# Earlier homes for expert loads, constant products in TensorE's gaps, permuted unit rows, and a last stretch in column pieces

## The chip, the cores and the metric

One core of one Trainium2 chip runs the whole layer as one program. The metric is the device time of one execution in microseconds. Before the change it is 576.29 us, the median of 3 runs (576.2 to 576.31).

## The reference, cut to what matters

One decoder layer over 256 tokens of width 1024, all in float32:

```python
m = MixerBlock(x)                         # gated DeltaNet, stick-breaking attention, RG-LRU; gated merge; @ w_out
x = layer_norm(ALPHA * x + m, ln1_g, ln1_b)
f = GroupedMoE(x)                         # 16 experts, the best of 4 groups, then 2 experts in it
x = layer_norm(ALPHA * x + f, ln2_g, ln2_b)

# GroupedMoE
scores = softmax(x @ w_router);  sel = scores + b_router
g_idx  = argmax over groups of (sum of the group's two best sel)
e_idx  = the two best sel in that group;  gate = scores[e_idx] / sum
h = silu(x @ w1[e]) * (x @ w3[e]);  y = sum over e of (h * gate) @ w2[e]
```

`w1` and `w3` are 16 x 1024 x 512, `w2` is 16 x 512 x 1024: 96 MB of expert weights in all.

## The kernel before

The kernel is written by hand: one program for each engine, ordered by semaphores. SP issues nearly all loads, in one fixed order. The tokens stand on 128 partitions in two chunks (c = 0, 1).

The mixer comes first. Its dense weights arrive in units of 1 MB. ScalarE rounds a unit to a high part and GpSimd subtracts that for the low part, so that TensorE can form the product in three passes (`split_hi`, `split_lo`). The last four units are those of `w_out` (`OUT0` to `OUT0 + 3`). The first two of them have homes of their own in the ring; VectorE splits the second. The mix runs over `kh` (two halves of the depth), c and n (two halves of the columns), into banks 6, 7, 0, 1.

Then comes the first norm. `mixed` adds the residual and takes statistics, `inv_std` on ScalarE and `norm_terms` make the factors, and `normalise` writes the unit rows `xhat` from `x1`. `xhat_hi` (ScalarE) and `xhat_lo` (VectorE) split them into `x1h` and `x1l`, which stand feature by feature, grouped by remainder modulo 8, and so read `xhat` in steps of eight elements. The routing is a chain of small passes on VectorE; it ends with the mask (L1615). TensorE turns the mask into positions by four small products (L1178 to L1181). From these VectorE forms the first set of one-hot picks (`pick_set`), and TensorE gathers the tokens of four experts by products with it (L1193). VectorE then writes the seeds, ALPHA * x1 after the norm's gain and bias, into banks 0 to 3 (L1645, L1648), where the experts' results are added up. The norm's gain and bias rows are `ln_gb`.

The experts run in 8 pairs, two experts side by side in TensorE's columns (`two_experts`, L1208). Each weight matrix of an expert arrives in two halves of 1 MB; a pair takes 12 halves, and there are 96. They go in turn into 19 homes (`places`), made of ring halves and of tiles that are free by then. Half k goes into home k mod 19. The first 19 loads are issued one by one as soon as the last reader of the home is done; each later one waits for `used`, which TensorE raises behind every two halves it has read. Of the first 19, load 16 goes over `x1`, load 17 over `ln_gb` and load 18 over `xhat`; so 17 and 18 wait for the seeds. Behind the products of a pair ScalarE and VectorE split the result, and TensorE scatters it back to the token rows (L1233), one pair later; for the last pair, at the very end.

The last norm follows: statistics of both chunks (L1702, L1704), then for each chunk the centring times the gain (L1709) and a pass over all 1024 columns with the inverse deviation and the bias (L1713), all on VectorE, and one store of 512 KB per chunk.

## Time and profile before

| | |
|---|---|
| time, median of 3 runs | 576.29 us |
| time of the profiled execution | 575.45 us, of which its span is 573.7 |
| TensorE busy | 528.0 us (92%) |
| VectorE, ScalarE, GpSimd busy | 241.8, 218.9, 218.9 us |
| mean of the DMA engines | 258 GB/s over the span |

The busy shares are means over stages with different limits. The mixer ends at about 335 us, the experts' products run from 354.7 to 559.6 us, and the last norm and the stores take the rest. Which engine or transfer limits a stage is read from the slices, the waits and the chain that ended last. 1.75 us of the profiled execution lie outside its span.

### The profile page before, as it was taken

What the parts mean: (1) busy time and instruction counts of PE and PEld (TensorE: products, weight loads), DVE (VectorE), ACT (ScalarE), POOL (GpSimd) and SP (SyncE); (2) the same over time, 40 slices, a digit from 0 to 9 for tenths busy, and PEclk for the clock granted to TensorE, in tenths of its full rate; (3) what the DMA queues carried; (4) which work ended last, traced back from release to release, by engine and by line L of the source; (5) the groups of instructions that cost most, each with busy time, mean ns of one, the idle gap of its engine ahead of it and who ended that gap; (6) DMA issues with size and microseconds to landing.
All of it is one profiled execution on the core that took longest, in us unless ns stands there. A gap on an engine that the chain in (4) does not pass through costs nothing.

```text
span 573.7 us, 8366 instructions
## 1 busy us (share of the span) xinstructions
PE 528.0 (92%) x3413; PEld 389.9 (68%) x3413; DVE 241.8 (42%) x372; ACT 218.9 (38%) x266; POOL 218.9 (38%) x191
## 2 busy tenths in 40 slices
PE   4999999999999999999987957999999999999891
PEld 3999979999998998889986845334443543354230
DVE  3499526623221894254798477111220202021006
ACT  3353692443354756779973052011210201020002
POOL 7376797835436684557799500000000000000000
PEclk9999999999999999999998986999999999999996
DMA  8755643424242442432879659999999999999971
GB/s 238 228 176 140 182 132 112 147 77 144 75 132 89 147 147 79 142 122 100 294 269 403 280 217 367 422 422 421 421 421 421 421 419 423 420 420 423 420 316 73
DMA packets 55580, 147.79 MB, mean 258 GB/s; under 512 B 6269, under 2 KB 37110, under 8 KB 43254
## 3 DMA queue, kind: packets, MB, share of 16 engines
q1 hardware_dynamic: 54166, 145.94, 66.9%
q0 software_dynamic: 288, 1.05, 0.5%
q8 instruction: 27, 0.44, 0.3%
q10 hardware_dynamic: 1088, 0.26, 0.2%
q14 instruction: 11, 0.09, 0.0%
HBM read 146.19 MB, written 1.05 MB: 257 GB/s over the span
## 4 chain that ended last, share of the span: by engine, by line
PE 67%; POOL 5%; DMA 5%; DVE 4%; ACT 2%; issue 2%; SPq 0%; DVEq 0%; POOLq 0%; ACTq 0%
PE ps L1208 25%; PE ps L887 13%; PE ps L898 6%; DMA ring<-in_moe_w_dram 5%; POOL w_lo L566 4%; PE ps L1193 3%; PE ps L856 3%; PE ps L1233 2%; PE ps L1157 2%; PE ps L1017 2%; PE ps L1010 2%; PE ps L1165 1%; POOL out_lo L566 1%; ACT w_hi L599 1%; PE ps L1099 1%
## 5 line engine op out<-in xcount | busy, mean ns | idle before, releaser
L566 POOL TENSOR_TENSOR w_lo<-ring,w_hi 128x512 fp32r<-128x512 f32 x136 | 183.8, 1384 | 101.6 <-ACT w_hi L599 101.3
L887 PE MATMUL ps<-xh,w_hi 128*128 128x256 f32 x480 | 121.4, 292 | 6.1 <-ACT w_hi L599 4.1
L887 PE MATMUL ps<-xl,w_hi 128*128 128x256 f32 x480 | 117.7, 284 | 0.0
L887 PEld LDWEIGHTS ps<-xh,w_hi 128*128 128x128 f32 x480 | 92.6, 193 | 8.3 <-issue 4.9
L887 PEld LDWEIGHTS ps<-xl,w_hi 128*128 128x128 f32 x480 | 92.7, 193 | 0.5 <-issue 0.5
L1208 PE MATMUL ps<-ring,qk 128*64 128x512 f32 x328 | 80.9, 593 | 2.5 <-DMA ring<-in_moe_w_dram 2.5
L599 ACT ACTIVATE w_hi<-ring 128x2048 fp32r<-128x2048 f32 x36 | 68.9, 1915 | 25.6 <-PE ps L898 18.1
L898 PE MATMUL ps<-xh,w_lo 128*128 128x256 f32 x480 | 64.6, 285 | 0.0
L898 PEld LDWEIGHTS ps<-xh,w_lo 128*128 128x128 f32 x480 | 60.1, 191 | 0.5 <-POOL w_lo L566 0.2
L1208 PEld LDWEIGHTS ps<-ring,qk 128*64 128x64 f32 x328 | 26.1, 137 | 47.1 <-issue 46.7
L1679 DVE TENSOR_TENSOR yT<-yT,ps 128x512 f32<-128x512 f32 x8 | 5.5, 688 | 103.1 <-PE ps L1208 103.1
L1208 PE MATMUL ps<-ring,yT 128*64 128x512 f32 x160 | 42.9, 595 | 0.0
L1208 PE MATMUL ps<-dn,qk 128*64 128x512 f32 x104 | 39.1, 593 | 1.3 <-DMA tmp<-in_moe_w_dram 1.3
L1691 DVE SCALAR_TENSOR_TENSOR y_slot_lo<-ps,small,y_slot_hi 128x512 fp32r<-128x512 f32 x16 | 12.0, 751 | 57.0 <-ACT y_slot_hi L836 57.0
L836 ACT ACTIVATE y_slot_hi<-ps,small 128x512 fp32r<-128x512 f32 x16 | 11.0, 688 | 54.8 <-PE ps L1208 54.8
L829 ACT ACTIVATE yT<-ps 128x512 f32<-128x512 f32 x8 | 4.8, 599 | 65.9 <-PE ps L856 65.9
L1208 PEld LDWEIGHTS ps<-ring,yT 128*64 128x64 f32 x160 | 13.2, 137 | 21.3 <-issue 20.5
L1208 PEld LDWEIGHTS ps<-dn,qk 128*64 128x64 f32 x104 | 12.0, 137 | 22.0 <-issue 22.0
L1208 PE MATMUL ps<-tmp,qk 128*64 128x512 f32 x56 | 25.3, 594 | 0.0
L827 ACT ACTIVATE yT<-ps 128x512 f32<-128x512 f32 x8 | 4.8, 598 | 53.1 <-PE ps L1208 53.1
L887 PE MATMUL ps<-held,w_hi 128*128 128x256 f32 x96 | 23.6, 286 | 0.3 <-DVE y_lo L1529 0.3
L887 PE MATMUL ps<-y_lo,w_hi 128*128 128x256 f32 x96 | 23.3, 283 | 0.0
(324 smaller groups left out, 877.3 us busy)
## 6 DMA issues: line engine op xcount, KB each, us to landing
ring<-in_moe_w_dram SPq DMA_DIRECT2D x61, 1024.0 KB, 19.8
dn<-in_moe_w_dram SPq DMA_DIRECT2D x20, 1024.0 KB, 22.2
ring<-in_w_in_dram SPq DMA_DIRECT2D x18, 1024.0 KB, 5.8
ring<-in_w_merge_dram SPq DMA_DIRECT2D x12, 1024.0 KB, 5.5
tmp<-in_moe_w_dram SPq DMA_DIRECT2D x10, 1024.0 KB, 20.7
xin<-in_moe_w_dram SPq DMA_DIRECT2D x5, 1024.0 KB, 24.8
ring<-in_w_out_dram SPq DMA_DIRECT2D x4, 1024.0 KB, 8.6
ring<-in_w_up_dn_dram SPq DMA_DIRECT2D x2, 1024.0 KB, 5.0
```

Of the source, the lines that this page charges most:

```text
L566: last = nc.gpsimd.tensor_tensor(lo_place(n)[:, part], raw_unit(n)[:, part], hi_place(n)[:, part].bitcast(F32), ALU.subtract)
L599: nc.scalar.activation(hi_place(n), raw_unit(n), ACT.Copy).then_inc(S["hi_ready"], 1)
L856: return nc.tensor.transpose(dst, src, ident[0:k, 0:k])
L887: mm(dst[j], wh[:, k, o:o + P], rhs[:, k, :], start=(k == 0 and rhs is x_hi and j % 2 == 0), stop=False, skip_group_check=True)
L898: last = mm(dst[j], wl[:, k, o:o + P], x_hi[:, k, :], start=False, stop=(k == ks - 1), skip_group_check=True)
L1010: last = mm(heads(3 + 2 * c)[:, h, :], AT[:, c, h, :], M[:, c, h, :], start=True, stop=True)
L1017: last = mm(heads(4 + 2 * c)[:, h, :], MT[:, c, h, :], XS[:, c, h, :], start=True, stop=True)
L1157: mm(bank(MIX[2 * c + n]), part[:, k, :], wh[:, k, :], start=(kh == 0 and k == 0 and part is mh), stop=False, skip_group_check=True)
L1193: last = mm(bank(4 + q)[:, k * SET:(k + 1) * SET], part[:, c, 2 * q + k, :], pick_r[:, c, :], start=(k == 0 and c == 0 and part is x1h), s ...
L1208: last = mm(dst[e * SLOTS:(e + 1) * SLOTS, :], lhsT[:, half * steps + k, e * SLOTS:(e + 1) * SLOTS], w[:, k, n * 512:(n + 1) * 512], start ...
L1233: last = mm(bank(2 * c + half), pickT[:, i % 2, c * P:(c + 1) * P], part[:, half * 512:(half + 1) * 512], start=False, stop=False, skip_gr ...
L1691: stt(y_slot_lo[:, part], bank(6 + half), slot_gate[:, i % 2:i % 2 + 1], y_slot_hi[:, part].bitcast(F32), ALU.mult, ALU.subtract).then_inc ...
```

## The change

The two first units of `w_out` and their low parts move from the ring into `dn`, so two ring halves become the first two homes for expert halves, and the order of the homes changes. On SP's queue the expert halves are issued earlier; the rows of the first norm's gain and bias are loaded from SP behind the first half of the mix instead of from GpSimd. The last two expert halves are loaded in two column pieces each, and TensorE waits for the second pieces apart.

On TensorE, 16 and 8 products of constants are added before and after the position products; nothing reads what they write. The unit rows are written in the order in which the split reads them, so `normalise` reads in steps of eight elements and the split reads unit steps; the second chunk's low split moves behind the first picks. The seeds are formed from the permuted rows in two passes over PSUM.

The last norm goes by column halves: statistics begin with the first halves; chunk 0 is scaled by ScalarE and its bias added by GpSimd; chunk 1 stays on VectorE; there are four stores of 256 KB. Some semaphores are merged.

```diff
--- before.py
+++ after.py
-        out_lo = [again(f"out_lo_{n}", [P, UNIT], ring_at + at * 4)[:] for n, at in enumerate((3 * SLOT, 4 * SLOT + UNIT))]
...
+        out_lo = [again(f"out_lo_{n}", [P, UNIT], dn_at + (2 + 2 * n) * 4096)[:] for n in range(2)]
...
-        xhat_k = xhat[:].rearrange("p c (d k) -> p c k d", k=KD)
+        xhat_k = xhat[:].rearrange("p c (k d) -> p c k d", k=KD)
+        x1_k = x1.rearrange("p c (d k) -> p c k d", k=KD)
...
         def raw_unit(n):
             if own_home(n):
-                return ring_half(3 + n - OUT0, n - OUT0)
+                return flat(dn[:, 2 + 2 * (n - OUT0):4 + 2 * (n - OUT0), :])
...
-        places = [ring_half(3, 1), ring_half(5, 0), ring_half(1, 0), ring_half(2, 0), ring_half(1, 1),
-                  ring_half(4, 0), ring_half(2, 1), ring_half(5, 1), flat(tmp4[:, 2:4, :]),
-                  flat(dn[:, 0:2, :]), ring_half(0, 0), ring_half(0, 1), ring_half(3, 0), ring_half(4, 1),
-                  flat(dn[:, 6:8, :]), flat(tmp4[:, 0:2, :]), flat(dn[:, 2:4, :]), flat(dn[:, 4:6, :]),
-                  flat(xin[:])]
+        places = [ring_half(3, 0), ring_half(4, 1), ring_half(3, 1), ring_half(5, 0), ring_half(1, 0),
+                  ring_half(2, 0), ring_half(1, 1), ring_half(4, 0), ring_half(2, 1), ring_half(5, 1),
+                  flat(tmp4[:, 2:4, :]), flat(dn[:, 0:2, :]), flat(tmp4[:, 0:2, :]),
+                  ring_half(0, 0), ring_half(0, 1), flat(dn[:, 6:8, :]), flat(dn[:, 2:4, :]),
+                  flat(dn[:, 4:6, :]), flat(xin[:])]
...
+            def load_last(cols):
+                for n in (HALVES - 2, HALVES - 1):
+                    dst = places[n % PLACES].rearrange("p (k n) -> p k n", n=D)
+                    src = moe_src["w2"][PAIRS - 1, n % 2][:, UNIT:2 * UNIT].rearrange("p (k n) -> p k n", n=D)
+                    signal = place_loaded[n % PLACES] if cols == 0 else last_loaded
+                    sp.dma_start(dst[:, :, 512 * cols:512 * cols + 512],
+                                 src[:, :, 512 * cols:512 * cols + 512]).then_inc(signal, 16)
...
             load_dense(OUT0)
             wait_used(sp, UP0 + 1)
             load_dense(UP0 + 5)
-            sp.wait_ge(S["merged_ready"], 2)
             load_dense(OUT0 + 1)
+            load_half(0)
             wait_used(sp, UP0 + 2)
             load_dense(OUT0 + 2)
+            sp.wait_ge(S["merged_ready"], 2)
+            load_half(1)
             sp.wait_ge(S["yc_ready"], 1)
-            load_half(0)
+            load_half(2)
             wait_used(sp, UP0 + 3)
             load_dense(OUT0 + 3)
             sp.wait_ge(S["merged_ready"], 4)
-            load_half(1)
+            load_half(3)
             wait_used(sp, UP0 + 4)
-            load_half(2)
-            load_half(3)
+            load_half(4)
+            load_half(5)
             wait_used(sp, UP0 + 5)
-            for k in (4, 5, 6):
+            for k in (6, 7, 8):
                 load_half(k)
             sp.wait_ge(S["merged_ready"], N_UPS)
-            load_half(7)
-            load_half(8)
+            load_half(9)
+            load_half(10)
             sp.wait_ge(S["merged_split"], 2)
-            load_half(9)
+            load_half(11)
+            sp.wait_ge(S["mix_half"], 1)
+            for n, w in ((0, ln1_g), (1, ln1_b)):
+                sp.dma_start(ln_gb[:, n, :], w[0].partition_broadcast(P)).then_inc(S["params_in"], 16)
+            load_half(12)
             sp.wait_ge(S["mix_psum"], 2 * TC)
-            for k in range(10, 16):
+            for k in range(13, 16):
                 load_half(k)
             sp.wait_ge(S["x1T_psum"], 4)
             sp.wait_ge(S["xhat_ready"], TC)
...
             sp.wait_ge(S["seeded"], 2 * TC)
             load_half(17)
...
-            for k in range(PLACES, HALVES):
+            for k in range(PLACES, HALVES - 2):
                 sp.wait_ge(S["used"], (k - PLACES) // 2 + 1)
                 load_half(k)
+            sp.wait_ge(S["used"], (HALVES - 1 - PLACES) // 2 + 1)
+            load_last(0)
+            load_last(1)
...
             for n, w in ((0, ln2_g), (1, ln2_b)):
-                sp.dma_start(ln2_gb[:, n, :], w[0].partition_broadcast(P)).then_inc(S["ln2_in"], 16)
-            for c in range(TC):
-                sp.wait_ge(S["y_final"], c + 1)
-                sp.dma_start(out[0, c * P:(c + 1) * P, :], y_out[:, c, :]).then_inc(S["out_stored"], 16)
-            sp.wait_ge(S["out_stored"], 16 * TC)
+                sp.dma_start(ln2_gb[:, n, :], w[0].partition_broadcast(P)).then_inc(S["params_in"], 16)
+            for n in range(2):
+                part = slice(512 * n, 512 * n + 512)
+                sp.wait_ge(S["y_final_0"], n + 1)
+                sp.dma_start(out[0, 0:P, part], y_out[:, 0, part]).then_inc(S["out_stored"], 16)
+            for n in range(2):
+                part = slice(512 * n, 512 * n + 512)
+                sp.wait_ge(S["y_final_1"], n + 1)
+                sp.dma_start(out[0, P:T, part], y_out[:, 1, part]).then_inc(S["out_stored"], 16)
+            sp.wait_ge(S["out_stored"], 16 * 2 * TC)
...
-            pool.wait_ge(S["yb_psum"], 1)
-            for n, w in ((0, ln1_g), (1, ln1_b)):
-                pool.dma_start(ln_gb[:, n, :], w[0].partition_broadcast(P)).then_inc(S["ln_in"], 16)
             for n in range(UP0 + 2, N_DENSE):
                 if n != OUT0 + 1:
                     split_lo(n)
+            pool.wait_ge(S["params_in"], 16 * 7)
+            for n in range(2):
+                part = slice(512 * n, 512 * n + 512)
+                pool.wait_ge(S["ln_rstd"], TC + 2 + n)
+                step(nc.gpsimd.tensor_tensor(y_out[:, 0, part], y_out[:, 0, part], ln2_gb[:, 1, part], ALU.add),
+                     "y_final_0")
...
+            def final_std(c):
+                act.wait_ge(S["ln_var"], TC + (1, 4)[c])
                 step(nc.scalar.activation(rstd2[:, c:c + 1], mv2[:, c, 1:2], ACT.Ln, bias=eps_ln))
                 step(nc.scalar.activation(rstd2[:, c:c + 1], rstd2[:, c:c + 1], ACT.Exp, scale=-0.5),
                      "ln_rstd")
+            final_std(0)
+            for n in range(2):
+                act.wait_ge(S["ln_var"], TC + 2 + n)
+                step(nc.scalar.activation(y_out[:, 0, 512 * n:512 * n + 512], bank(n), ACT.Copy,
+                                          scale=rstd2[:, 0:1]), "ln_rstd")
+            final_std(1)
...
+                        elif 2 * c + n == 3:
+                            last.then_inc(S["mix_half"], 1)
...
+            def keep_running(n):
+                for _ in range(n):
+                    mm(bank(7), ones_r[:], bc(strict_r[:], 1, 4), start=True, stop=True, skip_group_check=True)
+            keep_running(16)
...
+            keep_running(8)
...
+                        elif i == PAIRS - 1 and c == TC - 1:
+                            last.then_inc(S["scattered_n0"], 1)
...
+                        if n and i == PAIRS - 1:
+                            pe.wait_ge(last_loaded, r * 32 + 32)
...
-                step(ts(xhat[:, c, :], x1[:, c, :], rstd2[:, c:c + 1], nmr[:, c:c + 1], ALU.mult, ALU.add),
+                step(ts(xhat_k[:, c], x1_k[:, c], rstd2[:, c:c + 1], nmr[:, c:c + 1], ALU.mult, ALU.add),
...
-            xhat_lo(1)
...
             pick_set(0)
+            xhat_lo(1)
...
             for c in range(TC):
-                step(stt(xhat[:, c, :], xhat[:, c, :], ALPHA, ln_gb[:, 0, :], ALU.mult, ALU.mult))
+                by_feature = xhat_k[:, c].rearrange("p k d -> p d k")
                 for n in range(2):
                     part = slice(n * 512, (n + 1) * 512)
-                    stt(bank(2 * c + n), ln_gb[:, 1, part], ALPHA, xhat[:, c, part], ALU.mult, ALU.add
+                    last = stt(bank(2 * c + n).rearrange("p (d k) -> p d k", k=KD),
+                               by_feature[:, n * 512 // KD:(n + 1) * 512 // KD, :], ALPHA,
+                               ln_gb[:, 0, part].rearrange("p (d k) -> p d k", k=KD), ALU.mult, ALU.mult)
+                step(last)
+                for n in range(2):
+                    part = slice(n * 512, (n + 1) * 512)
+                    stt(bank(2 * c + n), ln_gb[:, 1, part], ALPHA, bank(2 * c + n), ALU.mult, ALU.add
                         ).then_inc(S["seeded"], 1)
...
-            for c in range(TC):
-                dve.wait_ge(S[f"scattered_{c}"], n_rounds)
-                for n in range(2):
-                    last = nc.vector.bn_stats(stats2[:, c, 6 * n:6 * n + 6], bank(2 * c + n))
-                step(last)
-                step(nc.vector.bn_aggr(mv2[:, c, :], stats2[:, c, :]), "ln_var")
-            dve.wait_ge(S["ln2_in"], 16 * 2)
-            for c in range(TC):
-                for n in range(2):
-                    part = slice(n * 512, (n + 1) * 512)
-                    last = stt(y_out[:, c, part], bank(2 * c + n), mv2[:, c, 0:1], ln2_gb[:, 0, part],
-                               ALU.subtract, ALU.mult)
-                step(last)
-                dve.wait_ge(S["ln_rstd"], TC + c + 1)
-                step(stt(y_out[:, c, :], y_out[:, c, :], rstd2[:, c:c + 1], ln2_gb[:, 1, :],
-                         ALU.mult, ALU.add), "y_final")
+            def final_stats(c, n):
+                dve.wait_ge(S[f"scattered_{c}" if n else "scattered_n0"], n_rounds)
+                return nc.vector.bn_stats(stats2[:, c, 6 * n:6 * n + 6], bank(2 * c + n))
+            def centred(dst, c, n):
+                part = slice(512 * n, 512 * n + 512)
+                return stt(dst, bank(2 * c + n), mv2[:, c, 0:1], ln2_gb[:, 0, part], ALU.subtract, ALU.mult)
+            final_stats(0, 0)
+            final_stats(1, 0)
+            step(final_stats(0, 1))
+            step(nc.vector.bn_aggr(mv2[:, 0, :], stats2[:, 0, :]), "ln_var")
+            dve.wait_ge(S["params_in"], 16 * 7)
+            for n in range(2):
+                step(centred(bank(n), 0, n), "ln_var")
+            step(final_stats(1, 1))
+            step(nc.vector.bn_aggr(mv2[:, 1, :], stats2[:, 1, :]), "ln_var")
+            for n in range(2):
+                last = centred(bank(2 + n), 1, n)
+            step(last)
+            dve.wait_ge(S["ln_rstd"], TC + 4)
+            for n in range(2):
+                part = slice(512 * n, 512 * n + 512)
+                stt(y_out[:, 1, part], bank(2 + n), rstd2[:, 1:2], ln2_gb[:, 1, part], ALU.mult, ALU.add
+                    ).then_inc(S["y_final_1"], 1)
```

## Rows read from the trace of the kernel before

**Rows 1.** The page, section 2: GB/s of the DMA engines in 40 equal slices.

```profile
GB/s 238 228 176 140 182 132 112 147 77 144 75 132 89 147 147 79 142 122 100 294 269 403 280 217 367 422 422 421 421 421 421 421 419 423 420 420 423 420 316 73
```

**Rows 2.** Stretches of 2 us: busy us (count) by engine, granted clock, DMA share, GB/s.

```profile
326.00:328.00 2.00, 2.00 (x11) 1.65 (x10) 1.24 (x2) 0.00 (x0) 0.00 (x0) 1.00 0.00 0
...
346.00:348.00 2.00, 0.00 (x0) 0.00 (x0) 1.79 (x7) 0.00 (x0) 0.00 (x0) 0.50 1.01 426
...
354.00:356.00 2.00, 2.00 (x13) 1.02 (x13) 1.69 (x3) 1.80 (x4) 0.00 (x0) 1.00 0.53 115
356.00:358.00 2.00, 2.00 (x12) 0.72 (x10) 0.00 (x0) 0.00 (x0) 0.00 (x0) 1.00 0.90 324
```

**Rows 3.** Timeline of SP, its DMA issues: start us, us, count.

```profile
335.26 2.06 SPq L395 DMA_DIRECT2D ring<-in_moe_w_dram  x4
...
340.37 14.40 SPq L395 DMA_DIRECT2D dn<-in_moe_w_dram  x2
354.82 0.72 SPq L395 DMA_DIRECT2D xin<-in_moe_w_dram  x1
358.37 11.10 SPq L395 DMA_DIRECT2D ring<-in_moe_w_dram  x8
...
567.92 3.10 SPq L504 DMA_DIRECT2D out_dram<-ring  x2
```

**Rows 4.** Chain that ended last, in order of time: start us, us, what.

```profile
348.89 5.85 PE ps L1193 x32
...
401.23 4.02 PE ps L1193 x32
...
528.61 27.29 DMA ring<-in_moe_w_dram
555.95 3.68 PE ps L1208 x16
```

**Rows 5.** Waits of TensorE after 500 us: us in total, times, longest.

```profile
PE ps L1208 <- DMA ring<-in_moe_w_dram: 2.5, 2, 1.3
```

**Rows 6.** Timeline of TensorE in the last pair.

```profile
546.09 0.61 PE L1208 MATMUL ps<-dn,qk 128*64 128x512 f32 x1 [1.33 <-DMA tmp<-in_moe_w_dram]
...
552.21 3.65 PE L1208 MATMUL ps<-dn,yT 128*64 128x512 f32 x16
```

**Rows 7.** Timeline of VectorE, from normalising to the seeds.

```profile
339.46 0.81 DVE L1563 TENSOR_SCALAR xin<-dn,small 128x1024 f32<-128x1024 f32 x1
...
344.55 0.19 DVE L1615 TENSOR_TENSOR mask_r<-small 128x32 fp32r<-128x32 f32 x1
344.77 2.02 DVE L1568 TENSOR_TENSOR xl<-xin,xh 128x1024 fp32r<-128x1024 f32 x1
...
349.38 1.23 DVE L1645 SCALAR_TENSOR_TENSOR xin<-xin,dn 128x1024 f32<-128x1024 f32 x1
350.64 1.30 DVE L1648 SCALAR_TENSOR_TENSOR ps<-dn,xin 128x512 f32<-128x512 f32 x2
...
353.11 1.30 DVE L1648 SCALAR_TENSOR_TENSOR ps<-dn,xin 128x512 f32<-128x512 f32 x2
```

**Rows 8.** Timeline of TensorE, last position product.

```profile
345.45 0.36 PE L1181 MATMUL ps<-mask_r,ones_r 128*128 128x16 f32 x1
```

**Rows 9.** VectorE by line and shape: busy us, mean ns, idle before.

```profile
L1518 DVE TENSOR_TENSOR vc<-vc,dn 128x1024 f32<-128x1024 f32 x1 | 3.3, 3300 | 1.6 <-ACT dn L760 1.6
```

**Rows 10.** Timeline of VectorE at the end.

```profile
562.01 1.29 DVE L1702 BATCH_NORM_STATS2 small<-ps 128x6 f32<-128x512 f32 x2 [0.89 <-PE ps L1233]
...
565.16 1.41 DVE L1709 SCALAR_TENSOR_TENSOR ring<-ps,small,ring 128x512 f32<-128x512 f32 x2
...
569.37 1.28 DVE L1713 SCALAR_TENSOR_TENSOR ring<-ring,small 128x1024 f32<-128x1024 f32 x1
```

**Rows 11.** Timeline of GpSimd: low parts, four to a unit.

```profile
274.77 5.06 POOL L566 TENSOR_TENSOR w_lo<-ring,w_hi 128x512 fp32r<-128x512 f32 x4
282.84 22.02 POOL L566 TENSOR_TENSOR w_lo<-ring,w_hi 128x512 fp32r<-128x512 f32 x12 [3.01 <-ACT w_hi L599]
```

More of the change, by code:

```diff
@@ L492, in _ @@
                 with sp.Fori(1, n_rounds) as r:
-                    for k in range(HALVES):
+                    for k in range(HALVES - 2):
                         if k == 0:
@@ L514, in _ @@
             step(nc.gpsimd.affine_select(out=ident[:], in_=ident[:], compare_op=ALU.not_equal, fill=1.0,
-                                         base=0, pattern=[[-1, P]], channel_multiplier=1), "ident_ready")
-            step(nc.gpsimd.memset(tmp4[:, 3, :], 0.0), "bd_zeroed")
+                                         base=0, pattern=[[-1, P]], channel_multiplier=1), "constants")
+            step(nc.gpsimd.memset(tmp4[:, 3, :], 0.0), "constants")
             nc.gpsimd.memset(ones[:], 1.0)
@@ L558, in _ @@
                     channel_multiplier=-1)
-            step(end, "consts")
+            step(end, "constants")
             def split_lo(n):
```

28 lines of the change are left out of this document (15 added, 13 removed).

## The prediction, made before the change was run

> **What bounds the kernel now.** I read the page's slices first. The DMA engines move 417 to 423 GB/s in nearly every slice from 358 us to the end of the expert stage, and only 280 and 217 GB/s in the two slices from 315 to 344 us [rows 1]. That points to two questions: is the expert stage bound by its weights, and what are the two poor slices worth?
>
> The 2 us stretches answer half of the second one. At 326 us nothing moves; at 346 us the engines are full; in 354 to 356 us they fall dry again (115 GB/s) and come back in the next stretch [rows 2]. SP's timeline says why. Six loads go out at 335.26 when the mix is done. The next one follows at about 340.4, and the one after only when an entry that began at 340.37 ends at 354.77: this is load 17, held by the wait for the seeds. Load 18 follows at 354.82, and load 19 at 358.37, with the first home that the experts give back [rows 3].
>
> The chain of waits shows who wins at the end: the last expert load, issued at 528.61, lands at 555.90, and TensorE's last products start at 555.95 [rows 4]. TensorE waits for weights only in the last pair: 2.5 us on ring homes [rows 5] and 1.33 us at 546.09 [rows 6], 3.8 in all. So from load 17 to the end the DMA engines are the bound: 79 loads of 1.049 MB at 421 GB/s take 197 us, from about 356.5 to 553.5, and 2 us more until the last has landed. TensorE is only 3.8 us behind them.
>
> From this follows the rule of the sum: **the stage ends as much earlier or later as load 17 is issued**, because there are 19 homes, and loads 17 and 18 wait for the seeds in both kernels.
>
> **The change part by part.** Sums are made against the profiled execution (span 573.7, time 575.45); the median shown, 576.29, is 0.84 above it, and I add the difference to the median.
>
> *Homes and order of the loads: 0.* Before, 10 loads (0 to 9) are out ahead of the mix's end; after, 13, with the two norm rows (1 MB) between. They fill the hole at 326 us, 4 MB or 10 us of it. But loads 13 to 16 still follow the mix, the last at about 341, and are then through by 347 instead of 354.3; then nothing can be issued until the seeds are done. The hole moves from in front of load 10 to in front of load 17. Three loads, 7.5 us, are won and lost again. GpSimd's two issues leave its queue; its next unit could start earlier, but it idles 3.01 us behind that unit, waiting for ScalarE [rows 11]: 0. SP takes the issues over in a hole, and what is queued behind them (load 12, then the wait for the mix) is not late.
>
> *Constant products: 0 on the path.* TensorE's clock stood at 0.50 at 346 us [rows 2], after an idle stretch, and the first gather takes 5.85 us where the second takes 4.02 [rows 4]. The 16 and 8 products can win these 1.8 us. If the 8 run at half clock, they end about 4.5 us after the mask, as does what the gather waits for. Either way TensorE gets up to 1.8 us more slack in a stage that waits for weights, so nothing comes of it, and nothing is lost if the clock stays low.
>
> *Unit rows by partition: the seeds come later.* VectorE's path to the seeds [rows 7], step by step:
> - Normalising chunk 1 takes 0.81 with unit steps. It will read every eighth element. The nearest row is the split of the same rows with one operand in steps of eight: 2.02, where a pass with two unit-step operands from SBUF takes 1.23. Times 2.02/1.23 it becomes 1.34: +0.5 (ends: 0, and 2.02, that is +1.2). The Trainium skill ("VectorE: DVE Perf Modes", section "Mode 2×_2P — use both read ports for one tensor") says that a one-source fp32 pass in SBUF takes two results a clock through both read ports, which a pass with two tensors cannot; 0.81 against 1.23 agrees. If the stepped read loses that mode the upper end holds, and the sum would be 577.6.
> - The split moves behind the picks and gets unit steps: 1.23 + 0.03 for 2.05. But it no longer covers the position products: the mask ends at 344.74, the last product at 345.81 [rows 8], with 0.1 to be seen 1.17 us exposed. 1.17 + 1.26 - 2.05 = +0.4 (without the gain of the unit step, +1.2).
> - Seeds now: 349.38 to 354.41 = 5.03. After: per chunk two passes of 512 that read in steps of 512 bytes, then two into PSUM. With unit steps a pass is half of 1.30 = 0.65; stepped, times 1.64, 1.07. 4 x 1.07 + 4 x 0.65 + 0.1 for two waits = 6.98: +1.95. Ends: unit price +0.3; and 3.30 us per 1024 elements, the slowest pass from SBUF here [rows 9], 1.65 a pass: +4.3.
>
> Sum +2.85 for load 17, and with it for each landing behind it. The normalising of chunk 0 has cover: VectorE then waits for the mix's last bank until 335.3.
>
> *Last halves in column pieces: 0.* The first columns land some 2.5 us before the second. But TensorE isn't waiting there: from 546.09, when its last waited load is in, it has 9.8 us of work (products, scatter, hidden rows, the products of 552.21, 3.65 us) [rows 6], and four loads take 9.96. It meets the last landing to within 0.1 us, so it starts the first columns at the same distance behind that load as before, and finishes the second as before. Behind the added wait for the second columns stand only these products and the last scatters. If the 2 KB rows of the pieces move more slowly, 1.8 us of the second columns' time is slack. Were TensorE faster there, 1.8 us would be won.
>
> *Norm in column pieces: -2.2.* Before, VectorE works from 562.01 to 570.65 [rows 10], starting 0.89 after the last low part. Let E be that part's end, 561.12. After: two statistics of first halves E+0.03 to 1.32, inside the scatter's time; the third to 2.0, aggregate to 2.26, two centrings of chunk 0 (0.75 each, with waits) to 3.83, last statistic 4.56, aggregate 4.81, two centrings (1.41) 6.25, two last passes (1.41) E+7.7. Before: 570.65 - 561.12 = 9.53. So -1.8. Chunk 0 goes on over ScalarE and GpSimd beside that: ScalarE's second piece is ready at E+4.6 (an estimate, with 0.75 a piece as for VectorE's centring), GpSimd's at 1.27 to 1.84 us a piece [rows 11] by E+7.5 at the latest, so its store goes out ahead of the last one. If GpSimd were slower than 1.9 us a piece, it would set the end. The last store has 256 instead of 512 KB and followed VectorE's end by 3.07 us [rows 3]: -0.4 (ends: 0, and half a store's 1.25 us, -0.6).
>
> Merged semaphores cost nothing: each wait counts loads that are issued in that order long before.
>
> Sum: +2.85 - 2.2 = +0.65. Time 576.29 + 0.65 = **576.9**; with all stepped passes at their low ends 574.7, with all at their high ends 580.8.
>
> **The rivals.**
> - *Steps cost nothing* (faster). Normalising 0.81, split 1.26, seeds 5.3: load 17 comes 0.65 later, minus 2.2 = -1.55: 574.7. For it: seeds go to PSUM, where no stepped row exists. Against: the one stepped row of these data is 0.8 us dearer.
> - *The early loads carry through* (faster). If load 17 found the engines busy, TensorE would be the bound: the last products end at 559.6 - 3.8 - 0.9 for the gather = 554.9, the old rest of 14.1 less 2.2 behind them: 566.8, or -6.9: 569.4. Against it: 17 homes are filled before the seeds in both kernels.
> - *The 512-byte step is dearer than the 32-byte one* (slower). At 1.65 a seed pass, 4 x 0.58 = 2.3 more: 579.2. It decides from (1.15 - 0.65)/4 + 1.07, about 1.2 us a pass. For it: no row has that step. The Trainium skill ("SBUF — State Buffer", section "Door 1: The DMA port swizzle") prices an access by whether it moves to another 16-byte line, and both steps do; by that they cost the same, and the rival falls. No run here shows it.
>
> **How the numbers follow.** Forecast 0.53, steps free 0.2, carried through 0.05, dearer step 0.22. 0.2% is 1.15 us, about what a measurement of this kernel can tell from no change. The forecast's own spread (normalising to +1.2, split without its gain, stores) is 575.5 to 578.2, so it gives 0.06 to faster and 0.1 to slower. Faster: 0.05 + 0.16 + 0.06 = 0.27. Slower: 0.18 + 0.1 = 0.28, the last 0.1 being the forecast with a dear normalising. Same: 0.45. The range takes in both stepped-pass cases and leaves out the carried one: 573.8 to 579.2.
>
> **What would show it.** The seeds' end and load 17's issue near 357.3, and dry DMA engines from about 347 to 359, show the bound right; an issue before 355 shows the stepped prices wrong. Normalising near 1.3, split near 1.25, four seed passes near 1.1. The first gather near 4 us with clock 1.00 and longer waits of TensorE for weights in the last pairs. Last products that start with the first columns long landed. VectorE's end 7.7 us after the last low part. Wrong altogether if the engines still move data at 350 us, or if TensorE ends the expert stage without waiting.

## The result and the profile after

The changed kernel takes 574.91 us (median), the kernel before 576.5 beside it: a ratio of 0.9968, 95% interval 0.996 to 0.9975, so 1.4 to 2.3 us faster. The forecast was no change (576.9); the sign was missed. The profiled execution took 574.94, its span 573.2.

Stretches of 2 us after, columns as in [rows 2]:

```profile
326.00:328.00 2.00, 2.00 (x11) 1.65 (x10) 0.90 (x2) 0.00 (x0) 0.00 (x0) 1.00 1.01 309
...
346.00:348.00 2.00, 1.26 (x7) 1.16 (x8) 1.05 (x7) 0.00 (x0) 0.00 (x0) 0.93 1.02 430
348.00:350.00 2.00, 2.00 (x6) 1.42 (x5) 1.90 (x5) 0.00 (x0) 0.00 (x0) 0.50 0.13 53
350.00:352.00 2.00, 1.03 (x6) 0.50 (x5) 1.83 (x6) 0.00 (x0) 0.00 (x0) 0.72 0.00 0
...
356.00:358.00 2.00, 2.00 (x12) 0.72 (x10) 1.97 (x4) 0.66 (x2) 0.00 (x0) 1.00 0.00 0
358.00:360.00 2.00, 2.00 (x12) 0.69 (x10) 1.25 (x2) 0.00 (x0) 0.00 (x0) 1.00 0.50 123
...
362.00:364.00 2.00, 2.00 (x12) 0.72 (x10) 0.00 (x0) 0.60 (x1) 0.00 (x0) 1.00 1.00 414
364.00:366.00 2.00, 2.00 (x12) 0.69 (x10) 0.00 (x0) 0.00 (x0) 0.00 (x0) 1.00 1.02 430
```

The hole has moved as forecast: data flow at 326 us, where nothing moved before, and the DMA engines stand dry from 349 to 359 us, where they were full until 354 [rows 2]. SP's timeline (start, us) gives the reason:

```profile
336.70 0.81 SPq L400 DMA_DIRECT2D ring<-in_moe_w_dram  x2
337.54 20.78 SPq L400 DMA_DIRECT2D dn<-in_moe_w_dram  x3
358.36 0.43 SPq L400 DMA_DIRECT2D xin<-in_moe_w_dram  x1
359.23 16.98 SPq L400 DMA_DIRECT2D ring<-in_moe_w_dram  x10
...
568.03 1.68 SPq L532 DMA_DIRECT2D out_dram<-ring  x2
569.83 0.99 SPq L536 DMA_DIRECT2D out_dram<-ring  x2
```

Load 17 ends the entry of 337.54 and is out at 358.3, load 18 at 358.36. Before, load 18 followed at 354.82 [rows 3]. VectorE, the position products to the seeds:

```profile
340.90 1.32 DVE L1621 TENSOR_SCALAR xin<-dn,small 128x1024 f32<-128x1024 f32 x1
...
347.46 0.17 DVE L1684 TENSOR_REDUCE small<-ps 128x1 f32<-128x16 f32 x1 [0.77 <-PE ps L1234]
...
349.15 1.22 DVE L1626 TENSOR_TENSOR xl<-xin,xh 128x1024 fp32r<-128x1024 f32 x1
...
351.28 2.07 DVE L1705 SCALAR_TENSOR_TENSOR ps<-xin,dn 128x512 f32<-128x512 f32 x2
353.38 1.29 DVE L1711 SCALAR_TENSOR_TENSOR ps<-dn,ps 128x512 f32<-128x512 f32 x2
354.59 2.05 DVE L1705 SCALAR_TENSOR_TENSOR ps<-xin,dn 128x512 f32<-128x512 f32 x2
356.67 1.29 DVE L1711 SCALAR_TENSOR_TENSOR ps<-dn,ps 128x512 f32<-128x512 f32 x2
```

Against [rows 7]: normalising 1.32 (1.34 forecast, 0.81 before), split 1.22 (1.23), a stepped seed pass 1.03 (1.07), all seeds 6.68 (6.98); only the exposed wait, 0.77 instead of 1.17, is clearly shorter. And the tail, VectorE's timeline:

```profile
562.20 0.75 DVE L1754 SCALAR_TENSOR_TENSOR y_slot_lo<-ps,small,y_slot_hi 128x512 fp32r<-128x512 f32 x1 [0.91 <-ACT y_slot_hi L873]
562.87 1.88 DVE L1764 BATCH_NORM_STATS2 small<-ps 128x6 f32<-128x512 f32 x3
...
567.59 1.42 DVE L1768 SCALAR_TENSOR_TENSOR ps<-ps,small,ring 128x512 f32<-128x512 f32 x2
569.05 1.41 DVE L1785 SCALAR_TENSOR_TENSOR ring<-ps,small,ring 128x512 f32<-128x512 f32 x2
```

From the last low part's end (562.95) to VectorE's end (570.46) it is 7.5 us, as forecast (7.7), where [rows 10] make it 9.53.

So most prices of the forecast stand nearly so in the profile, and yet the time went the other way. The two profiled executions differ by 0.5 us only, the medians by 1.6; so a pair of profiles can't settle it, and the experiments had to.

**How the runs are compared.** The table cuts each profiled execution into pieces. *Start*: how much later VectorE's ninth operation stands than at 19.88 us in the first profile of before; from there the mixers run alike, so this is subtracted from the mix's end. *Mix end*: issue of the first load that waits for it. Then the steps from it to load 17's issue, from load 18's issue to load 19's, the loads whose bytes have arrived 20 us after load 18's issue, from that issue to the landing of load 93's last part, and from there to the end of the span. Load 93 is the last one that is whole in all kernels. A load lands in 16 parts: the trace has 16 semaphore events for each. "Alone" is the kernel before with one part added; these kernels also carry the merged semaphores. "Undone" is the changed kernel with one part as before. One execution of the kernel before took 616.86 us, at a granted clock of 0.83 where the others have 0.97, and is left out as slow.

| kernel | median, ratio to before | start | mix end | to 17 | 18 to 19 | loads in by 20 | 18 to 93 landed | to the end |
|---|---|---|---|---|---|---|---|---|
| before, three profiles | 576.5 | 0.0, -0.1, 0.8 | 335.3, 335.2, 336.4 | 19.2 | 3.54, 3.61, 3.54 | 7.36, 7.18, 7.09 | 196.1, 196.1, 196.4 | 22.8 |
| semaphores alone | 577.13, 1.0007 | 0.7 | 336.4 | 19.2 | 3.74 | 7.09 | 195.9 | 22.8 |
| norm alone | 574.40, 0.9961 | 0.2 | 335.4 | 19.2 | 3.69 | 7.14 | 195.8 | 20.4 |
| homes alone | 575.78, 0.9986 | 0.4 | 336.0 | 19.2 | 3.71 | 7.17 | 195.7 | 22.8 |
| rows alone | 578.71, 1.0033 | 0.2 | 336.1 | 21.5 | 3.37 | 7.41 | 195.8 | 22.8 |
| products alone | 576.44, 0.9997 | 1.2 | 336.3 | 19.3 | 3.70 | 7.17 | 195.8 | 22.8 |
| halves alone | 576.06, 0.9994 | 1.0 | 336.3 | 19.2 | 3.71 | 7.09 | 196.1 | 22.5 |
| changed, three profiles | 574.91, 0.9968 | 0.8, 0.8, 0.4 | 335.9, 336.0, 335.0 | 21.2 to 21.3 | 0.87, 2.31, 2.57 | 7.48, 7.45, 7.42 | 194.9 to 195.0 | 20.0 |
| rows undone | 573.47, 0.9952 | 1.1 | 335.9 | 19.3 | 1.78 | 7.41 | 195.1 | 19.8 |
| homes undone, two profiles | 575.36, 0.9987 | 0.2, 1.0 | 335.2, 336.3 | 21.3 | 2.23, 2.33 | 7.44, 7.41 | 194.9 | 20.0 |
| norm undone | 576.56, 1.0005 | 1.3 | 335.9 | 21.2 | 2.63 | 7.45 | 195.0 | 22.2 |
| products undone | 575.49, 0.9974 | 1.3 | 336.0 | 21.6 | 2.48 | 7.45 | 195.0 | 20.0 |
| halves undone | 575.21, 0.9966 | 1.3 | 336.0 | 21.2 | 2.63 | 7.44 | 195.0 | 20.5 |
| rows undone, seeds first | 571.69, 0.9918 | 0.5 | 335.0 | 18.4 | 2.67 | 7.46 | 195.0 | 19.9 |

The intervals of the ratios are some 0.0012 to 0.0018 (0.7 to 1.0 us) to either side. The pieces tell more: the step to load 17, the stretch to load 93 and the end repeat within 0.3 us, mostly within 0.1, from profile to profile.

### The profile page after: what moved, and what is told of

Same layout as the page of the kernel before. It is cut to its first block, busy times and chain, and to the rows that moved or that the text cites. A ratio compares the mean times of both kernels' runs of the same rounds, so it can differ in the third digit from the quotient of the medians.

```text
span 573.2 us, 8426 instructions
## 1 busy us (share of the span) xinstructions
PE 533.1 (93%) x3437; PEld 393.5 (69%) x3437; DVE 237.9 (41%) x374; ACT 217.8 (38%) x268; POOL 220.8 (39%) x191
## 4 chain that ended last, share of the span: by engine, by line
PE 67%; POOL 5%; DMA 5%; DVE 4%; ACT 2%; issue 2%; DVEq 0%; POOLq 0%; ACTq 0%
PE ps L1262 26%; PE ps L932 13%; PE ps L943 7%; DMA dn<-in_moe_w_dram 5%; POOL w_lo L598 3%; PE ps L1247 3%; PE ps L901 3%; PE ps L1202 2%; PE ps L1287 2%; PE ps L1062 2%; PE ps L1055 2%; PE ps L1210 1%; POOL out_lo L598 1%; ACT w_hi L636 1%; PE ps L1144 1%
## 5 line engine op out<-in xcount | busy, mean ns | idle before, releaser
L624 POOL TENSOR_TENSOR ring<-ring 128x512 f32<-128x512 f32 x2 | 2.5, 1264 | 242.4 <-ACT ring L891 242.3
L1262 PE MATMUL ps<-ring,qk 128*64 128x512 f32 x312 | 84.4, 594 | 2.2 <-DMA dn<-in_moe_w_dram 1.3
L1262 PE MATMUL ps<-tmp,qk 128*64 128x512 f32 x64 | 28.5, 594 | 2.6 <-DMA ring<-in_moe_w_dram 1.3
L1262 PEld LDWEIGHTS ps<-ring,yT 128*64 128x64 f32 x176 | 13.3, 137 | 21.4 <-issue 20.5
```

Of the source, the lines that this page charges most:

```text
L1262: last = mm(dst[e * SLOTS:(e + 1) * SLOTS, :], lhsT[:, half * steps + k, e * SLOTS:(e + 1) * SLOTS], w[:, k, n * 512:(n + 1) * 512], start ...
```

## The experiments

**The changed kernel again.** No edit.

> The changed kernel once more, unaltered, beside runs of the kernel before: what a comparison here can tell. Theory A (the change is a sum of parts: seeds later, last norm shorter, and about 1.5 us that the sum didn't have): 1.4 to 2.0 us below the kernel before, load 17 issued near 358 and 2.1 us more after the mix's end than in [rows 3]. Theory B (the measured gain is a chance of which executions were compared): the difference to before is under 0.8 us here.

574.35, ratio 0.9967 (0.9952 to 0.9981): the gain is no chance of the comparison, and theory B falls.

**Unit rows, split and seeds as before.**

```
-xhat_k = xhat[:].rearrange("p c (k d) -> p c k d", k=KD)
+xhat_k = xhat[:].rearrange("p c (d k) -> p c k d", k=KD)
 # xhat_lo(1) back behind the mask; per chunk one unit-step pass and two into PSUM
```

> The changed kernel with the unit rows, the place of the split and the seeds as before; all else as changed. Theory A (the expert stage ends as much later as load 17 is issued): load 17 goes out 2.1 us earlier against the mix's end, and the time is 2.1 us below that of the changed kernel, about 572.8. Rival C (the later seeds are absorbed behind load 17, by slack that the landings have): load 17 2.1 us earlier, but the time within 0.6 us of the changed kernel, and TensorE's waits for weights in the last pairs longer.

573.47, ratio 0.9952 (0.9934 to 0.997): 0.9 us below the changed kernel timed beside it (574.35), 1.4 below 574.91, so by the medians between theory A's 2.1 and rival C's 0.6. The executions of each kernel scatter over some 2 us; the lowest and the highest lie 1.5 and 1.7 us below those of the changed kernel. In the pieces it is 1.9 at load 17. Of SP's timeline:

```profile
337.83 18.79 SPq L400 DMA_DIRECT2D dn<-in_moe_w_dram  x3
356.66 0.43 SPq L400 DMA_DIRECT2D xin<-in_moe_w_dram  x1
```

The entry that ends with load 17 is 18.79 us long instead of 20.78. What is won there is passed on to the landing of load 93, all but 0.2 us (195.1 instead of 194.9): the pieces speak for theory A, and the medians alone would not decide. TensorE's waits for weights do not get longer (4.1 us in all after 500 us), so rival C's mechanism is not there.

**Homes, order and GpSimd's issues as before.** The edit takes back what the diff changes in `out_lo`, `raw_unit`, `places`, the order of the first loads and the issue of the norm's rows.

> The changed kernel with the homes, the raw homes of out 0 and out 1, the order of the loads and GpSimd's two issues of the norm's rows as before; all else as changed. Theory A (loads that come earlier than the seeds are won and lost again): the same time as the changed kernel within 0.6 us, the engines dry again at 326 us and busier at 348 to 354. Rival D (the missing 1.5 us is the gain of the homes and of GpSimd's two issues): 1.3 to 1.8 us above the changed kernel, about 576.4, and the mix's end later by that.

575.36, ratio 0.9987 (0.9974 to 1.0): 1.0 us above the changed kernel timed beside it, between theory A's bound and rival D. The stretches show the hole back in its old place:

```profile
326.00:328.00 2.00, 2.00 (x10) 1.65 (x10) 1.04 (x2) 0.00 (x0) 0.00 (x0) 1.00 0.00 0
...
350.00:352.00 2.00, 1.77 (x8) 1.78 (x9) 1.97 (x3) 0.00 (x0) 0.00 (x0) 0.50 0.98 414
```

Dry at 326, full at 350, and behind load 17 every piece is as in the changed kernel. The hole's place costs nothing, then, and none of the pieces behind the mix's end shows what the homes are worth.

> The kernel with the homes and the order as before once more, for a second profile: its first one was the fastest of its 12 runs (573.78, median 575.36) and had no jump of the landings. Theory H (chance of the execution): the mix's end 0.7 us earlier than in the changed kernel, once the start is subtracted, as in the first, and a jump of about 1 us if the time is near the median. Rival L (the runs differ in the mixer): the landings after load 17 as in the first, and the mix's end later.

575.66; start 1.0, mix's end 336.34, landings as in the first profile, without a jump above 0.34. Rival L is nearer: these executions differ ahead of the mix's end, not behind it.

**The last norm as before.**

> The changed kernel with the last norm and its stores as before; all else as changed. Theory A (the norm's pieces take 2.0 off VectorE's end behind the last low part and 0.3 off the stores): 2.3 us above the changed kernel, about 577.2. Rival E (the tail is no gain of its own, since the pieces only move waiting from one engine to the next): within 0.6 us of the changed kernel.

576.56, ratio 1.0005 (0.999 to 1.0021): 2.2 us above the changed kernel timed beside it, and 2.2 in the piece behind load 93. Theory A holds, rival E falls.

**Without the constant products.** Both `keep_running` calls are left out.

> The changed kernel without TensorE's 16 and 8 constant products; all else as changed. Theory A (TensorE has slack behind the gather, so its clock there pays nothing): the first gather takes up to 1.8 us longer at a granted clock of 0.50, TensorE's waits for weights get shorter by that, and the time stays within 0.5 us of the changed kernel (574.9). Rival F (the products win their 1.8 us, and this is the gain that the sum of the changed kernel lacked): 1.3 to 1.8 us above the changed kernel, 576.4.

575.49, ratio 0.9974 (0.9962 to 0.9986): 0.3 us above the changed kernel by the ratios, 0.6 by the medians, of which 0.3 stand in the step to load 17, since the position products then run at a granted clock of 0.50. Theory A; rival F falls.

**The last halves whole.** `load_last` and its wait are replaced by two `load_half`.

> The changed kernel with the last two halves of w2 loaded whole, as before; all else as changed. Theory A (TensorE is still busy when the first columns land): within 0.4 us of the changed kernel. Rival G (the column pieces let TensorE start on the first columns while the second travel, which is worth half of the 3.65 us of those products): 1.5 to 1.8 us above the changed kernel, 576.6, with a wait of TensorE ahead of its last products.

575.21, ratio 0.9966 (0.9953 to 0.998): no difference in the ratios; 0.4 us in the piece behind load 93, as TensorE's last products then start right behind the landing of the whole half. Rival G falls, and a little more than nothing is there.

**Rows as before and the seeds ahead of the gate's four small passes.**

> As the run with the unit rows, the split and the seeds as before, and the seeds moved ahead of the gate's four small passes on VectorE, which only the scatters need. Theory A (load 17's issue sets the stage): load 17 goes out another 0.8 us earlier against the mix's end, and the time is 2.3 to 2.8 us below the changed kernel, about 572.4. Rival C (behind load 17 something else, as TensorE's work, has become the bound): the same as the run with the rows in feature order, about 573.4.

571.69, ratio 0.9918 (0.9902 to 0.9934): 2.9 us below the changed kernel by the ratios and 4.7 below the kernel before, the best version here. Theory A once more: 0.9 us earlier at load 17 than with the gate first, and every piece behind it unchanged. Of its VectorE timeline, the seeds with nothing between picks and them:

```profile
348.22 0.69 DVE L1680 TENSOR_TENSOR pick_r<-slot_ids,small 128x512 fp32r<-128x512 f32 x1
348.83 1.22 DVE L1696 SCALAR_TENSOR_TENSOR xin<-xin,dn 128x1024 f32<-128x1024 f32 x1
...
352.55 1.30 DVE L1699 SCALAR_TENSOR_TENSOR ps<-dn,xin 128x512 f32<-128x512 f32 x2
353.76 0.18 DVE L1702 TENSOR_TENSOR small<-small,mask_r 128x32 f32<-128x32 f32 x1
```

**The kernel before again, twice, and the changed kernel a third time.** In the first profile of before, landings in steps of 2.49 us (the trace's semaphore events) have one jump of 1.11 us behind load 20, at 466 us, just behind a TensorE instruction load of 16 KB (463.4 us, 1.1 us on its DMA engine).

> The kernel before, unaltered, for a second profile. Theory H (an instruction load of 16 KB that falls on a DMA engine which has had one already sets back all later landings by about 1.1 us, and where they fall differs from execution to execution): landings in even steps of 2.49 us, with jumps of about 1.1 us at some of the instruction loads but not at the same ones as in the first profile, and the spread between the first and last of a load's 16 parts growing by as much. Rival J (the jump at 463 us belongs to the kernel before): the same jump at the same load.

576.58, ratio 0.9995 (0.9982 to 1.0007). A jump of 0.94 at 419 us, behind the instruction load of 414.9, and none at 466: theory H, rival J falls.

> The kernel before, for a third profile. Theory H: a jump of about 1 us again in half of such executions, at another instruction load; where there are two, a time near 577. Rival J (belongs to the kernel before): at 419 or 466 us as in the two profiles so far.

577.62 in this execution, and behind load 20 no single jump of 1 us, but one of 0.41 at 468, at the same load (59) as in the first profile, and smaller ones; 1.55 and 0.73 at loads 19 and 20. Yet from load 18 to load 93 the three come out alike (196.1, 196.1, 196.4), which chance alone wouldn't do.

> The changed kernel, for a third profile. Theory H: a jump of about 1 us in some of its executions too, if not in this one; its two profiles so far (574.9) have none. Theory M (the changed kernel has no jumps, and this is what made it faster than the sum): none here either.

573.68, no jump above 0.31, and 195.0 from load 18 to load 93. The 1.2 us are a property of the two kernels, as theory M has it, though the jumps are not all of it.

**More instructions.** 2048 small writes by GpSimd in a stage where it idles.

```
+pool.wait_ge(S["seeded"], 2 * TC)
+for again_ in range(4):
+    for n in range(512):
+        last = nc.gpsimd.memset(<one column of a tile no longer used>, 0.0)
+    step(last)
```

> The changed kernel, with 2048 one-column writes of zeros by GpSimd to tiles that are no longer used, from the seeds' end on, where GpSimd is idle: at one per 35 ns some 72 us, and instructions that have to be loaded as well. Theory H (instruction loads of 16 KB, each on one DMA engine, set back the landings of the experts' loads where they fall on the same engine twice): some eight more instruction loads between 358 and 435 us, jumps of the landings of about 1 us at some of them, a wider spread of a load's 16 parts, and 1 to 3 us more than the changed kernel, 575.9 to 577.9. Rival K (the jumps of the kernel before have nothing to do with instruction loads): the same landings as the changed kernel and 574.6 within 0.6 us.

584.26, ratio 1.0128 (1.0103 to 1.0152), 9.4 us above the changed kernel. GpSimd's timeline, and its instruction queue in the page's section 3 (packets, MB, share of the engines):

```profile
384.92 4.28 POOL L623 MEMSET past_bias<- 128x1 f32 x128 [0.73 <-issue]
389.89 4.28 POOL L623 MEMSET past_bias<- 128x1 f32 x128 [0.70 <-issue]
```

```profile
q14 instruction: 27, 0.22, 0.1%
```

128 writes, then a gap, every 5.0 us: the instructions come in loads of 8 KB, 16 more than in the changed kernel (11 there). At each of them the landings jump by about 0.6 us; load 93 lands 204.0 us behind load 18's issue instead of 194.9, 9.1 later, and the distance between the first and the last of a load's 16 parts grows from 1.7 to 11.4 us. It is one part alone: at load 60 fifteen parts land within 2.0 us of the first, the sixteenth 11.3 us behind it. The rate hardly shows it:

```profile
380.00:400.00 20.00, 20.00 (x96) 7.81 (x94) 1.44 (x2) 1.88 (x3) 17.21 (x516) 1.00 1.01 419
400.00:420.00 20.00, 20.00 (x108) 9.23 (x106) 4.09 (x7) 4.03 (x7) 17.08 (x511) 1.00 1.02 420
```

The last column has 419 and 420 GB/s, where the changed kernel has 422 and 421. By 180 us behind load 18's issue 71.3 loads are in instead of 71.6, or 0.6 us: a sixteenth of 9.1. So one DMA engine of 16 carries all of these loads and falls behind, and each landing waits for it. Theory H's mechanism, with a far higher price than I gave it; rival K falls.

**One part alone, added to the kernel before.**

> The kernel before with only the merged semaphores of the change and the two split ones. Theory H2 (in the kernel before, one DMA engine gets one TensorE instruction load more among the experts' loads than in every kernel changed so far; which one it gets hangs on the order of small transfers): 196.1 us from load 18's issue to the landing of load 93, as in the three profiles of the kernel before (196.12, 196.07, 196.35), and its time, 576.5; or 194.9 and about 575.3, if merely the semaphores shift that order. Rival N (one of the five larger parts does it): 196.1 and 576.5.

577.13, ratio 1.0007 (0.9992 to 1.0022), 195.9: the semaphores do nothing. Its stretches show something that the first profile of before does not have:

```profile
360.00:362.00 2.00, 2.00 (x12) 0.65 (x10) 0.00 (x0) 0.00 (x0) 0.00 (x0) 1.00 1.00 422
362.00:364.00 2.00, 2.00 (x12) 0.64 (x10) 0.00 (x0) 0.15 (x1) 0.00 (x0) 1.00 0.88 328
364.00:366.00 2.00, 2.00 (x12) 0.72 (x10) 0.00 (x0) 0.45 (x1) 0.00 (x0) 1.00 0.98 360
366.00:368.00 2.00, 2.00 (x12) 0.65 (x10) 0.00 (x0) 0.00 (x0) 0.00 (x0) 1.00 1.00 406
```

The engines run short between load 18 and load 20: (422 - 328) x 2 + (422 - 360) x 2 + (422 - 406) x 2 = 344 KB, 0.8 us of data that nothing brings back.

> As the kernel with the semaphores alone, plus the last norm in column pieces. Theory A: 2.3 us below that kernel, all of it behind the last low part; from load 18 to load 93 as in that kernel. If the norm's pieces also take the 1.2 us off the landings (rival N, this part): 194.9 there, and 3.5 below the kernel before, 573.0.

574.40, ratio 0.9961 (0.9946 to 0.9976); 2.4 us in the piece behind load 93. The forecast's term, at its size. From load 18 to load 93 195.8, so rival N falls for this part.

> As the kernel with the semaphores alone, plus the homes and the order of the loads. Theory A with what the runs showed: mix's end 0.7 us later, once the start is subtracted, and all else as in that kernel: 0.7 us above it, 577.2. Rival N (the homes take the 1.2 us off the landings): 194.9 from load 18 to load 93 and about 576.0.

575.78, ratio 0.9986 (0.997 to 1.0001): 0.8 us faster than before and 1.2 faster than the semaphores alone, where 0.7 slower was expected. Rival N has the time, but not the reason: from load 18 to load 93 it is 195.7, not 194.9. TensorE's waits in the mixer after 255 us, first with the semaphores alone:

```profile
PE ps L915 <- POOL w_lo L581: 4.0, 3, 2.1
PE ps L1174 <- DVE xl L1563: 2.4, 1, 2.4
```

then with the homes:

```profile
PE ps L918 <- POOL w_lo L587: 5.0, 3, 3.0
PE ps L1185 <- POOL out_lo L587: 1.6, 1, 1.6
```

A wait for VectorE goes, waits for GpSimd come, and the mix ends 0.4 us earlier.

> As the kernel with the semaphores alone, plus the unit rows by partition, with the split moved and the stepped seeds. Theory A: load 17 goes out 2.1 us later against the mix's end and the time is 2.1 us above that kernel, 578.6; without the constant products 0.3 us more. Rival N (with the later load 17 the engines have run dry for longer, and the landings lose 1.2 us less behind it): 194.9 from load 18 to load 93, and 577.4.

578.71, ratio 1.0033 (1.002 to 1.0046): load 17 2.3 us later, the time 1.6 us above the kernel with the semaphores alone. No shortage behind load 18 (7.41 loads in by 20 us), and yet 195.8 from there to load 93, since one jump of 0.92 at 455 us takes back what that saved: rival N's 194.9 is missed.

> As the kernel with the semaphores alone, plus TensorE's 16 and 8 constant products. Theory P (without them the first gather runs at a granted clock of 0.50, so the first home, and with it load 19, is handed back 3.4 to 3.7 us behind load 18's issue, the two loads 17 and 18 don't last that long at the DMA engines, and the landings lose 0.5 to 1.2 us for good): load 19 goes out 2.0 to 2.7 us behind load 18, load 20 lands 13.0 to 13.3 us behind it instead of 13.4 to 14.1, load 93 at 194.9 to 195.2 instead of 195.7 to 196.4, and the time is about 1.0 us below that kernel, 575.7. Theory A of the prediction (TensorE has slack there, so nothing comes of it): within 0.4 us of the kernel with the semaphores alone, 576.7.

576.44, ratio 0.9997 (0.9985 to 1.0009): nothing. Theory P's numbers fail at its first step, so the run doesn't test the rest of it. Load 19 goes out 3.70 us behind load 18 because the granted clock was lost all the same:

```profile
350.00:352.00 2.00, 0.92 (x5) 0.84 (x5) 1.83 (x7) 0.00 (x0) 0.00 (x0) 0.50 1.01 426
352.00:354.00 2.00, 2.00 (x11) 2.00 (x11) 1.97 (x3) 0.73 (x2) 0.00 (x0) 0.50 1.02 430
354.00:356.00 2.00, 2.00 (x13) 2.00 (x13) 1.97 (x3) 1.31 (x3) 0.00 (x0) 0.59 1.01 422
```

The gather of this run takes 6.03 us. With the products and the new homes (rows undone) the clock stayed at 1.00 and the gather took 4.09.

> As the kernel with the semaphores alone, plus the last two halves of w2 in column pieces. Theory A with theory P: load 93 lands 195.7 to 196.4 us behind load 18's issue as in that kernel, and the rest is 0.0 to 0.5 us shorter: 576.5. Rival N (the pieces take the 1.2 us off the landings): 194.9 and about 575.3.

576.06, ratio 0.9994 (0.9981 to 1.0007), 196.1 from load 18 to load 93, 0.3 us in the piece behind it. Rival N falls for the last part too: no part alone takes the 1.2 us off.

## Why the prediction was wrong

**The step that failed: "the stage ends as much earlier or later as load 17 is issued".** Load 17 came 2.1 us later and the last landings less than 1 us later. The rule holds between kernels that are alike behind load 17: rows undone, seeds first and the changed kernel have load 17 at 19.3, 18.4 and 21.2 us, and 194.9 to 195.1 from load 18 to load 93. It fails between before and after, where this stretch is 1.2 us longer in the kernel before. I had it as a fixed rate, 79 loads at 421 GB/s, and asked only when it starts. Two things in it were not fixed.

- *A shortage behind load 18.* Loads 17 and 18 alone bridge the time until the first home is given back, some 3.6 us behind the end of the first gather. In seven profiles where load 19 follows 3.54 us or more behind load 18, 7.1 to 7.2 loads are in by 20 us; in twelve where it follows within 3.4 us, 7.4 to 7.5: 0.3 loads, 0.7 us. Nothing brings this back: by the mean of its 16 parts load 93 lands 194.5 to 194.8 us behind load 18's issue in those seven, and 193.8 to 194.0 in the twelve, the run with more instructions left out. The first profile of before (3.54 us, 7.36 loads, 194.1) is nearly as good as the twelve, and it is the one I read:

```profile
362.00:364.00 2.00, 2.00 (x12) 0.72 (x10) 0.00 (x0) 0.41 (x1) 0.00 (x0) 1.00 0.98 414
```

With the later seeds, load 18 comes later and load 19 does not as much, so a part of what the seeds cost is given back: the mean is 194.7 with the semaphores alone and 193.9 with the rows alone. I had put TensorE's clock at "slack" there and did not follow the first home that hangs on it. That this distance is the cause is read from the profiles side by side; no run changed it by itself.
- *The slowest of 16 DMA engines.* Behind that mean, the last part of load 93 lands 1.0 to 1.1 us later in the changed kernel and those with one part undone, 1.2 to 2.0 in before and the kernels with one part alone, and 2.0 in the first profile of before, where this is nearly all of the 1.2 us. The parts show how it grows. In the changed kernel one part of load 22 is over 1 us behind the first, three of load 40, six of load 60 and ten of load 93, one more with each instruction load in between, and none is over 2.3 us behind. In the first profile of before one part goes from 1.95 to 3.13 us between loads 40 and 60, while all others stay within 2.0. So these loads set back one engine after another, and the landing jumps where one meets an engine that is last already. That such loads set back all landings the run with more instructions shows; why they meet the same engine less often after the change stays open.

**The term that was too large: the seeds, +2.85.** Load 17 moved by 1.9 to 2.1 us with the constant products (19.2 to 21.25), by 2.3 without. The products that I had at nothing let the position products run at full clock (0.77 exposed instead of 1.17), and the stepped passes were 0.3 us cheaper together. In the time, the rows cost 0.9 (undone) to 1.5 us (alone, against the semaphores alone, by the ratios); by the lowest and the highest execution of each set 1.5 and 1.7 undone, 2.1 and 1.9 alone, which is nearer to the pieces.

The normalising pass took 1.32: what the forecast had (1.34) by charging the step's factor, 2.02/1.23, to the pass of 0.81, and far below the 2.02 that stood for its upper end. The Trainium skill ("VectorE: DVE Perf Modes", section "Mode 2×_2P — use both read ports for one tensor") asks for SBUF and an even outermost dimension, which the stepped read has too; by that the mode stays. The trace agrees, if the step costs here what it cost the split [rows 7]. A pass that lost the mode and paid nothing for its step would stand near 1.23; no run separates the two. The seeds' 1.03 a pass with a step of 512 bytes stands beside 1.01 for half of the old split with 32 bytes [rows 7]: the rival of the dearer step falls, and the rule of the Trainium skill ("SBUF — State Buffer", section "Door 1: The DMA port swizzle") that was set against it agrees with the trace.

**Homes at 0:** 0.8 us gained alone (1.2 against the semaphores alone) and 1.0 undone, each with about 1 us of uncertainty; by the lowest and the highest executions 0.7 and 0.9 undone, but nothing clear alone (0.4 faster and 0.3 slower). 0.3 of it is at the mix's end: it lies at 335.2 to 335.4 or 336.1 to 336.4 with the old homes, at 335.0 or 335.9 to 336.1 with the new ones. I priced the issues taken from GpSimd and where the hole goes, which was right, but not that low parts and waits in the mixer change places. Where the rest is, and whether there is one, stays open.

**What held.** The bound (dry from 349 to 359, with the old homes full until 354; the slices read 419 to 423 GB/s [rows 1], not 417); the norm, -2.2, with -2.2 and -2.4 measured; the constant products, which won no more than 0.6 us in the time; the last halves, -0.3 to -0.4 in the piece behind load 93 against 0; TensorE's longer waits for weights. After 500 us, against [rows 5]:

```profile
PE ps L1262 <- DMA dn<-in_moe_w_dram: 2.6, 2, 1.3
PE ps L1262 <- DMA ring<-in_moe_w_dram: 2.3, 2, 1.3
```

4.9 us instead of 3.8; the weights still bound the stage. TensorE started the first columns without a wait, as forecast. The early loads did not carry through, and the steps were not free.

**The sum again, from the table:** mix's end -0.3, load 17 +2.05, load 18 to load 93 -1.2, the rest -2.8 (norm -2.4, halves -0.4): -2.25, where the time fell by 1.4 to 2.3. The forecast had 0, +2.85, 0 and -2.2. So all four terms were too high, by 0.3 to 1.2 each; the largest miss, 1.2, was in a stretch that it took as given.

## What to carry to other kernels

Where a stage runs at the full rate of the DMA engines, a later start is not its only way to lose: look at whether the last loads ahead of the first returned buffer bridge the time until it comes, and at the distance between the first and the last part of a load, which a rate of 420 GB/s hides. One profile of the kernel before is one draw: compare stretches between fixed points, over several profiles, before a term of 1 us is taken from it. Then take the wait that holds the queue (here the seeds) and clear its path of what only later work needs: four small passes moved behind the seeds gave another 0.9 us there.

## What the runs showed of the hardware that I had not expected

- **The start is a draw.** All kernels begin alike, but between 12 and 20 us an execution gains or loses up to 1.4 us (the column *start*), and keeps it to the end. It goes with the granted clock, and is mostly larger the later that comes back to 1.00: 0.50 from 11.6 to 15.0 us in the first profile of before (start 0.0), until 16.0 in the third of the changed kernel (0.4), from 10.7 to 17.5 with the rows undone (1.1). The mix's end has two values 1.0 us apart in the same way, beside a stretch at 0.50 between 305 and 315 us whose place and length differ. This is much of the scatter of 574.9 to 578.1 among runs of the kernel before.
- **Instruction loads cost landings.** An 8 KB load for GpSimd set all later landings back by 0.6 us, a 16 KB load for TensorE by up to 1.1, in this stage that is bound by the DMA engines. GpSimd's 16 loads all fell on one engine; TensorE's fell on one after another. The Trainium skill ("Runtime: NRT & Kernel Launch", section "Instruction fetch mechanics") has the sequencer fetch blocks of 16 KB by a DMA queue of its own, at a cost that is mostly hidden. TensorE's loads here are of that size, GpSimd's of half of it. GpSimd idles 0.7 us at each, but the transfers beside it pay more: where the two differ, the 9.1 us measured decide.
